# Output projection as four more Strassen units in the blend's block, with the norm's sums behind it

### Which function is being tuned?

```python
merged = sigmoid(ma_raw) * (y_a @ w_proj_a) + sigmoid(mb_raw) * (y_b @ w_proj_b)
x = x + merged @ w_out                 # the output projection
x = _rmsnorm(x, final_norm_w)          # end of the first block
# second block
h = rmsnorm(x, mix_norm)
z = h @ w_in_2                         # q, k, v, index heads, pool inputs
...
m = rmsnorm(mem, mem_norm)             # 256 memory tokens, used later
```

### What was edited?

`w_out` becomes units 16 to 19 of the blend's block, in the same seven-product form, reading `mT`. The residual `xr` is added within the combining steps of VectorE. Unit 15's last combining is split into quarters, each followed by the forms of `mT` that it completes. The memory's squares move to unit 10. ScalarE now weights the output tiles and squares them, VectorE adds the squares, and `follow` runs the first two tiles of the next projection in the same block, the first of them interleaved with the end of unit 19. Seven of the eight tiles of `hT` are scaled at the end of this block, so `mid_stage` scales one. In the opening, `x_first(1)` comes ahead of `x_second(0)`, and the product with the gate moves behind `third(u)`.

```diff
 def blend_unit(u):
     half, n = divmod(u, 8)
-    return half, n // 2 % 2, 2 * (n // 4) + n % 2
+    return (half, 2, n) if u >= BLEND_UNITS else (half, n // 2 % 2, 2 * (n // 4) + n % 2)
...
# tensor
+                def form_ready(u, n):
+                    if kind == 2:
+                        pe.wait_ge(m_formed, (0, 2, 4, 6, 9)[n])
...
                 def x_first(u):
+                    if is_out(u):
+                        pe.wait_ge(posted, 6)
                 def x_second(u):
                     pe.wait_ge(x1_out, u + 1)
+                    if is_out(u):
+                        pe.wait_ge(posted, 8)
...
+                def follow(n, k0, k1):
+                    for k in range(k0, k1):
+                        pe.wait_ge(weighted, k + 1)
+                        ins = nc.tensor.matmul(pX[:, n, :], core.slot(n)[:, k, :], hT[:, k, :], start=(k == 0),
+                                               stop=(k == KT - 1))
...
                 x_first(0)
+                x_first(1)
                 x_second(0)
...
-                for u in range(1, BLEND_UNITS):
-                    x_first(u)
-                    z_first(u)
+                for u in range(1, ALL_UNITS):
+                    if u not in (1, BLEND_UNITS + 1):
+                        x_first(u)
+                    if u != BLEND_UNITS:
+                        z_first(u)
...
                     z_third(u - 1)
                     y_second(u - 1)
+                    if u == BLEND_UNITS:
+                        x_first(u + 1)
+                        z_first(u)
                     y_first(u)
                     x_second(u)
...
+                    if u == 12:
+                        pe.wait_ge(mss_done, 1)
+                        nc.tensor.matmul(pa[:, 0:MEM], core.ones[:], mss, start=True, stop=True).then_inc(msum, 1)
                     z_second(u)
-                z_third(BLEND_UNITS - 1)
-                y_second(BLEND_UNITS - 1)
+                follow(0, 0, 2)
+                z_third(LAST)
+                follow(0, 2, 3)
+                y_second(LAST)
+                follow(0, 3, KT)
+                follow(1, 0, 2)
+                pe.wait_ge(acc_done, KT + 1)
+                nc.tensor.matmul(pb, core.ones[:], accw, start=True, stop=True).then_inc(sum_ready, 1)
+                nc.tensor.matmul(pa, core.ones[:], acc, start=True, stop=True).then_inc(sum_ready, 1)
+                follow(1, 2, KT)
# vector
...
+                    if u == BLEND_UNITS - 1:
+                        dve.wait_ge(posted, 7)
+                        mixed_form(1, 0, 2).then_inc(m_formed, 1)
+                        dve.wait_ge(m_formed, 1)
+                        mixed_form(2, 0, 2)
                     third(u)
-                rest(BLEND_UNITS - 1)
-                gated(BLEND_UNITS - 1)
+                chain(gated_part(u, 1, Q, T))
+                chain(gated_part(u, 0, 0, Q))
+                chain(mixed_form(1, 3, 4))
+                mixed_form(2, 3, 4)
+                rest_21(u)
+                chain(gated_part(u, 0, Q, T))
+                mixed_form(1, 2, 3).then_inc(m_formed, 1)
+                mixed_form(2, 2, 3).then_inc(m_formed, 2)
+                rest_12(u)
+                gated_part(u, 1, 0, Q).then_inc(posted, 1)
+                mixed_form(3, 0, H).then_inc(m_formed, 2)
+                sums_ahead(BLEND_UNITS + 1)
+                second(BLEND_UNITS)
+                mixed_form(4, 0, H).then_inc(m_formed, 3)
+                third(BLEND_UNITS)
+                for u in range(BLEND_UNITS + 1, ALL_UNITS):
+                    second(u)
+                    rest_21(u - 1)
+                    rest_12(u - 1)
+                    if u < LAST:
+                        sums_ahead(u + 1)
...
+                    third(u)
+                    for x in range(2):
+                        squares(2 * (u - 1 - BLEND_UNITS) + x)
...
+                nc.vector.tensor_tensor(lead[0], pX[:, 0, :], rs, ALU.mult)
+                for k in range(scaled):
+                    dve.wait_ge(lead_read, k + 1)
+                    nc.vector.tensor_tensor(hT[:, k], hT[:, k], rs, ALU.mult)
+                dve.wait_ge(lead_read, KT)
+                nc.vector.tensor_tensor(lead[1], pX[:, 1, :], rs, ALU.mult)
# mid_stage
-                for k in range(KT):
+                for k in range(SCALED, KT):      # SCALED = 7
                     nc.vector.tensor_tensor(hT[:, k], hT[:, k], rs1, ALU.mult).then_inc(h_ready, 1)
# build
-            blend_stage(core, yaT, vg, core.xT, gT, mT, xr, [core.first_tiles("w_out", range(4))])
-            residual_norm_stage(core, "w_out", mT, "mix", xr, "final", rs1[:],
...
+            blend_stage(core, yaT, vg, core.xT, gT, mT, xr, memT, rs1[:], y2T[:, 2], [y2T[:, 3], y2T[:, 4]], SCALED)
```

More of the change, by code:

```diff
@@ L854 @@
 BLEND_UNITS = 16
+OUT_UNITS = 4
+ALL_UNITS = BLEND_UNITS + OUT_UNITS
 BLEND_RING = 3
@@ L868, in blend_load, with blend_stage @@
     slot = 4 + 2 * (u % BLEND_RING) + x
-    sp.dma_start(core.W[:, slot, :], core.dram["w_merge"][2 * pair + x, :, kind + 2 * half, :]).then_inc(core.w_in[slot], 16)
+    src = core.dram["w_out"][2 * pair + x] if kind == 2 else core.dram["w_merge"][2 * pair + x, :, kind + 2 * half, :]
+    sp.dma_start(core.W[:, slot, :], src).then_inc(core.w_in[slot], 16)
 def quarter(t, tokens, tile):
     return t[:, tile, 256 * tokens:256 * tokens + 256]
-def blend_stage(core, yaT, vg, uT, gT, mT, xr, ahead=()):
-    nc, dram, hT = core.nc, core.dram, core.hT
+def blend_stage(core, yaT, vg, uT, gT, mT, xr, memT, rs1, rs, lead, scaled):
+    nc, dram, hT, xT = core.nc, core.dram, core.hT, core.xT
     H = KT // 2
     Q = T // 2
+    LAST = ALL_UNITS - 1
     with ExitStack() as ctx:
@@ L887, in sb @@
             return ctx.enter_context(nc.sbuf_tensor("bl_" + name, shape, F32))
-        lw, lbias = sb("ln_w", [P, D]), sb("ln_b", [P, D])
+        lw = sb("ln_w", [P, D])
         st, mv, rstd = sb("stats", [P, NB, 2, 6]), sb("mean_var", [P, NB, 2]), sb("rstd", [P, NB])
-        ws = sb("w_s", [P, HEADS, P])
-        bs, biased = sb("b_s", [P, HEADS * P]), sb("biased", [P, NB, P])
+        room = sb("room", [P, 3 * D + T])
+        take = carve(room[:], 0)
+        ws, bs, lbias, biased = take(HEADS, P), take(HEADS * P), take(D), take(NB, P)
+        again = carve(room[:], 0)
+        sq, acc, accw, mss, mrs = again(2, T), again(T), again(T), again(MEM), again(MEM)
+        msq = flat(core.W[:, 2:4, :]).rearrange("p (k t) -> p k t", t=MEM)
+        wsq, wboth = sb("w_sq", [P, KT]), sb("w_both", [P, KT])
         h_forms, y_forms = sb("h_forms", [P, 3, H, Q]), sb("y_forms", [P, 3, H, Q])
@@ L906, in blend_stage @@
             "x1_out", "c11_out", "u2_out", "u3_out", "c21_out", "c22_out", "c12_out"))
-        summed, h_formed, y_formed = core.sem("weights_summed"), core.sem("h_formed"), core.sem("y_formed")
+        o11_out, u2_res, u3_res, x1_res = (core.sem("bl_" + n) for n in ("o11_out", "u2_res", "u3_res", "x1_res"))
+        summed, h_formed, y_formed, m_formed = (core.sem(n) for n in (
+            "weights_summed", "h_formed", "y_formed", "m_formed"))
         sig_done, posted = core.sem("sig_done"), core.sem("pair_done")
         m_done, y_done, dch = core.sem("mixed_done"), core.sem("y_done"), core.sem("dve_chain")
+        sq_done, acc_done, sum_ready, rs_ready, wb_ready, weighted, lead_done, lead_read = (core.sem("bl_" + n) for n in (
+            "squares", "squares_added", "sums", "rs", "weights", "weighted", "lead", "lead_read"))
+        mem_in, msq_done, mss_done, msum, mrs_ready = (core.sem(n) for n in (
+            "mem_loaded", "mem_squares", "mem_squares_added", "mem_sum", "mem_rs"))
         w0 = list(core.w_n)
@@ L947, in number, with is_out @@
             return 4 * half + pair
+        def is_out(u):
+            return u >= BLEND_UNITS
         with nc.Block() as block:
@@ L952, in _ @@
                 sp.dma_start(lw[:], dram["ln_w"][0:1].partition_broadcast(P)).then_inc(aux, 16)
-                sp.dma_start(lbias[:], dram["ln_b"][0:1].partition_broadcast(P)).then_inc(aux, 16)
-                sp.dma_start(bs[:], dram["b_s"][0:1].partition_broadcast(P)).then_inc(aux, 16)
-                sp.dma_start(ws[:], dram["w_s"][:]).then_inc(aux, 16)
+                sp.dma_start(lbias, dram["ln_b"][0:1].partition_broadcast(P)).then_inc(aux, 16)
+                sp.dma_start(bs, dram["b_s"][0:1].partition_broadcast(P)).then_inc(aux, 16)
+                sp.dma_start(ws, dram["w_s"][:]).then_inc(aux, 16)
                 sp.dma_start(xr[:], dram["xT"][:]).then_inc(x_in, 16)
-                for u in range(BLEND_RING, BLEND_UNITS):
+                for u in range(BLEND_RING, ALL_UNITS):
                     sp.wait_ge(y2_done, u - BLEND_RING + 1)
+                    if u == 10:
+                        sp.dma_start(memT, dram["memT"][:]).then_inc(mem_in, 16)
                     for x in range(2):
                         blend_load(core, sp, 2 * u + x)
-                for issue in ahead:
```

(150 more changed lines are left out.)

86 lines of the change are left out of this document (59 added, 27 removed).

### What did one profiled run look like?

One profiled execution on the slowest core, in us unless ns is written; L12 is line 12 of the kernel. 1 busy time (PEld: TensorE's weight loads), 2 busy tenths in 40 slices (PEclk: granted clock), 3 DMA queues, 4 the chain that ended last, 5 costly groups with the idle time before them and its releaser, 6 DMA issues. The chain is left out here.

```text
span 1531.9 us, 14470 instructions
## 1 busy us (share of the span) xinstructions
PE 1418.7 (93%) x5162; PEld 760.5 (50%) x5162; DVE 820.9 (54%) x1808; ACT 418.4 (27%) x682; POOL 56.4 (4%) x114
## 2 busy tenths in 40 slices
PE   7999999999999999999989999998899795989875
PEld 3455555555555558888854344445444433333321
DVE  5567677676776847776443348965333414211210
ACT  2434444443345315101110133134301430000000
POOL 0000000000000000000000000000000001122211
PEclk9999999999999999999999999999999996999998
DMA  7131111321110114222342121002023468999994
GB/s 283 29 109 55 51 46 42 100 66 55 55 42 28 42 53 154 83 83 83 111 164 79 39 82 55 28 9 83 28 71 143 167 253 341 402 407 407 411 404 131
DMA packets 38056, 201.94 MB, mean 132 GB/s; under 512 B 6880, under 2 KB 8800, under 8 KB 31072
## 3 DMA queue, kind: packets, MB, share of 16 engines
q1 hardware_dynamic: 30688, 186.29, 32.4%
q0 software_dynamic: 4608, 8.40, 2.3%
q10 hardware_dynamic: 2688, 6.29, 1.1%
HBM read 196.77 MB, written 12.58 MB: 137 GB/s over the span
## 5 line engine op out<-in xcount | busy, mean ns | idle before, releaser
L446 PE MATMUL gla_proj<-hT,weight_slots 128*128 128x512 f32 x864 | 378.1, 592 | 1.9 <-DVE hT L809 1.9
L446 PEld LDWEIGHTS gla_proj<-hT,weight_slots 128*128 128x128 f32 x864 | 160.9, 190 | 188.8 <-issue 188.1
L2734 PE MATMUL moe_banks<-weight_slots,moe_room 128*64 128x512 f32 x400 | 91.4, 605 | 12.6 <-DMA weight_slots<-in_w_gu 9.7
L1503 PE MATMUL mid_p_proj<-hT,weight_slots 128*128 128x512 f32 x208 | 94.7, 603 | 2.4 <-DVE hT L1671 2.4
L2886 DVE SCALAR_TENSOR_TENSOR moe_room<-moe_banks,moe_kept,moe_room 128x256 f32<-128x256 f32 x16 | 7.7, 484 | 125.8 <-ACT moe_room L2841 118.8
L600 ACT ACTIVATE gla_level_decay<-gla_level_decay 128x1024 f32<-128x1024 f32 x56 | 59.0, 1057 | 39.4 <-DVE gla_level_decay L729 39.0
L1503 PEld LDWEIGHTS mid_p_proj<-hT,weight_slots 128*128 128x128 f32 x208 | 39.7, 193 | 53.9 <-issue 52.8
L2734 PEld LDWEIGHTS moe_banks<-weight_slots,moe_room 128*64 128x64 f32 x400 | 29.0, 139 | 66.6 <-issue 53.1
L1328 PE MATMUL rn_p_out<-mT,weight_slots 128*128 128x512 f32 x128 | 58.4, 618 | 3.4 <-PEq L949 3.4
L472 PEld LDWEIGHTS gla_level<-gla_level_q,gla_level_k 128*128 128x128 f32 x448 | 55.0, 192 | 11.5 <-issue 11.5
L564 ACT COPY gla_raw<-gla_proj 128x512 f32<-128x512 f32 x38 | 22.4, 590 | 130.6 <-PE gla_proj L446 130.6
(11 more groups left out here) (453 smaller groups left out, 2310.5 us busy)
## 6 DMA issues: line engine op xcount, KB each, us to landing
weight_slots<-in_w_gu SPq DMA_DIRECT2D x25, 2048.0 KB, 27.6
weight_slots<-in_w_dn SPq DMA_DIRECT2D x11, 2048.0 KB, 37.8
weight_slots<-in_w_gla SPq DMA_DIRECT2D x40, 512.0 KB, 3.6
weight_slots<-in_w_merge SPq DMA_DIRECT2D x32, 512.0 KB, 4.2
weight_slots<-in_w_out SPq DMA_DIRECT2D x16, 512.0 KB, 4.1
weight_slots<-in_w_v SPq DMA_DIRECT2D x3, 2048.0 KB, 7.8
hT<-in_w_gu SPq DMA_DIRECT2D x3, 2048.0 KB, 37.0
weight_slots<-in_w_u SPq DMA_DIRECT2D x8, 512.0 KB, 5.9
```

What stands on the lines that cost most here:

```text
L446: last = nc.tensor.matmul(pj[:, n % 2, :], lhsT, rhs, start=(k == 0), stop=(k == KT - 1))
L1503: last = nc.tensor.matmul(pw[:, n % 2, :], a, b, start=(k == 0), stop=(k == KT - 1))
L2734: last = nc.tensor.matmul(pG[rows, e, :], hgT[:, k, rows], core.as_gate_up(at[k // 4])[:, x, k % 4, :], start=(k == 0), stop=(k == KT - 1))
```

### How long did it take before?

| What | Value |
|---|---|
| median of 3 runs | 1533.18 us (1533.16 to 1535.5) |
| profiled execution: own time, span | 1533.7 us, 1531.9 us |
| TensorE matmul busy over the span | 1418.7 us, 93% |
| VectorE / ScalarE busy | 820.9 us / 418.4 us |
| matmuls of `w_out`, busy | 58.4 us, 128 instructions |
| last matmul of the blend starts, first of `w_out` | 776.14 us + 1.89 us, 781.43 us |

### What was predicted before the run?

TensorE was taken to bound the kernel, with slack in VectorE. Savings of 6.8, 3.4 and 3.1 us, less about 1 us of waits, plus about 1 us from opening and next stage, made 13.3 us: 1520 us, range 1516 to 1525.

### Faster or slower?

Faster: a run takes 1.1% less time than it did.

| | before | after |
|---|---|---|
| median | 1533.17 us (1532.66 to 1535.5) | 1515.66 us (1514.87 to 1516.66) |
| span of the profiled execution | 1531.9 us | 1514.9 us |
| TensorE matmul busy | 1418.7 us, 93% | 1408.6 us, 93% |
| VectorE / ScalarE busy | 820.9 / 418.4 us | 839.8 / 424.7 us |

The ratio is 0.9887, 95% interval 0.9876 to 0.9899: 17.5 us less.

What follows compares the result with a forecast made beforehand.

Steps and rivals of the forecast that it cites:

- main sum: Output projection and its boundary: fewer TensorE cycles 6.8 us, boundary idle 3.4 us, low clock behind it 3.1 us, together 13.3 us.
- Seven products instead of eight: Output projection: 128 dense instructions, 55.0 us, become four units of seven groups, 48.2 us; 6.8 us removed.
- The boundary: Block boundary ahead of the output projection: its 3.4 us of idle time goes, and 3.1 us of slow clock behind it.
- low clock behind it: Behind the block boundary: clock at 0.66 for 10 us; first 32 dense instructions 16.8 us, 13.7 at full clock; 3.1 us goes.
- New waits on VectorE: Unit 15: wait for `third(15)` stays at 0.5 to 1 us; units 16 to 19 covered; about 1 us taken off.
- the reordered opening may give 0.5 to 1 us: Opening of the blend: its new order may give 0.5 to 1 us.
- about 1 us from the opening and the next stage together: Blend's opening and the next stage, `mid_stage`: about 1 us gained, which offsets about 1 us of new waits.
- the gap ahead of the next stage: Before `mid_stage`: the 2.4 us gap stays at about 2 us, since its first tile needs no scaling there.

### Why was the prediction right in its main sum and wrong in its size?

**Main cause.** The output projection took 13.9 us less from the blend's last unit to the first matmul of the next stage (86.09 to 72.18 us), of 17.0 us between the two profiled spans. Counted from the starts in the two timelines: 6.6 us are fewer columns (128 dense instructions, 55.0 us, against four units of 12.08 us), 3.6 us the block's boundary (3.40 us of it shown as idle), 3.1 us the stretch behind it at half clock, 0.4 us the memory's sum, which only moved into an earlier unit, 0.6 us a shorter gap ahead of the next stage; 0.4 us went to waits on VectorE. The forecast had 6.8, 3.4 and 3.1 us for the first three, 13.3 us. In the whole time, an eighth product in each new unit cost 5.0 us, TensorE held up ahead of the new units 6.9 us, and the two small edits undone 2.8 us, each tried alone.

**Seven products instead of eight: right.** The forecast took 6.8 us off for them. With an eighth product put into each of the four new units, its result unread, the kernel took 1520.65 us, 5.0 us more than the changed kernel, and in the profile 5.66 of the 6.91 us added came back. The rest, 1.2 us, ran in waits of TensorE for VectorE that the changed kernel still has at the change from the old units to the new. So TensorE sets the pace there, though VectorE is busy 8.6 of 10 us.

**The boundary: right in place.** The forecast gave the idle time 3.4 us and the low clock behind it 3.1 us; it read the clock as 0.66 for 10 us, which is the mean over that stretch: the clock stood at 0.50 for some 6 us. With TensorE held ahead of the first new unit until all of its input was ready, the changed kernel took 1522.6 us, 6.9 us more; a gap of 3.08 us came back, the granted clock fell to 0.50 behind it, and 16 instructions took 5.06 instead of 3.45 us. In the kernel before, 12 unread instructions in the boundary's gap (0.81 us idle instead of 3.40) kept the clock at full, and the next 32 instructions took 13.81 instead of 16.84 us. So it was the idle TensorE, not the table load or the loads of 4 MB that start with the block, as far as one profile of each kernel can show it.

**New waits on VectorE: right in place, too high in the sum.** The forecast was 0.5 to 1 us ahead of the last product of unit 15 that waits for `third`; the profile shows 0.51 us there, and no wait in the last three units. But the forecast took about 1 us off for new waits, though 0.61 us of this one had stood in the kernel before. By the starts 0.4 us were added, most of it ahead of the first product of unit 16 that reads a form of `mT`.

**The step that failed: "the reordered opening may give 0.5 to 1 us", and about 1 us from the opening and the next stage together.** By the traces this term, put at about 1 us, measured 5.2 us: 0.8 us in the opening, 2.1 us in the blend's units 4 and 5, 0.6 us in the gap ahead of the next stage and 1.7 us inside it. It is this term that put the time under the range. Two parts of it:

- The product with the gate, 1.22 us of VectorE, had stood ahead of the step `third` that TensorE waits for, in units 3 to 6. Moved behind it, the waits of 0.91 and 0.70 us in two of these units went, 2.1 us by the starts around them. The forecast named the opening's reorder only and gave this edit nothing. With this edit and the opening's order undone, the kernel took 1518.49 us, 2.8 us more than the changed kernel, and the waits were back at 0.79 and 0.57 us. The 2.1 us are thus shown by that run together with the 0.8 us of the opening, and alone by the trace.
- The next stage ran 1.7 us shorter (156.11 to 154.37 us up to the attention stage), because its first 16 instructions, up to its first sum, took 6.94 us at full clock, not 8.64. The forecast shortened the gap ahead of it by 0.4 us and left the clock as it was. The cause isn't settled. It isn't the shorter gap alone: with all eight tiles scaled in that stage again the gap was 2.44 us as before, and the stage still took 154.39 us. It isn't an earlier fall of the clock either: the kernel before without its earlier fall kept this one (8.60 us), and the changed kernel with an earlier fall and the 2.44 us gap did not get it. In all six kernels with the changed block it was absent in the profiled execution, in both without that block it was there. What in the new block keeps the clock up there, no run has tried.

**A term that no step had: clock falls elsewhere.** The attention stage, whose instructions the change doesn't touch, took 1.6 us more (91.71 to 93.29 us). In the kernel before, a wait of 2.60 us there was followed by a clock of 0.76; after the change the same wait was followed by 1.00, and a fall came 38 us later, where 16 small instructions took 4.53 instead of 2.38 us:

```profile
1101.91 2.38 PE L1994 MATMUL sa_fill<-sa_probsT,v 128*64 128x512 f32 x16 [0.50 <-ACT sa_probsT L2119]
```

```profile
1083.22 4.53 PE L2241 MATMUL sa_fill<-sa_probsT,v 128*64 128x512 f32 x16 [0.45 <-ACT sa_probsT L2366]
```

It isn't one fall that moved: the later one stands in six of the eight kernels profiled, and three of these have the one behind the 2.60 us wait as well. Over the eight this stage took 91.7 to 94.9 us. Nor can the 3.1 us of the boundary's clock be claimed for the whole time: the kernel before with the gap filled took 1531.13 us beside 1532.31, a ratio of 0.9994, interval 0.9981 to 1.0007, which leaves room for 2.9 us less but not for 3.1.

The Trainium skill, in TensorE: Matmul & The Clock Gate, section "What's actually happening", says that the monitor behind the gate runs freely and doesn't start anew with the kernel. By that rule the same gap may or may not bring a fall, by when it comes; the traces agree so far as the same gap of 2.60 us had one in five of the eight kernels and none in three. In two of them, both with TensorE held up ahead of the first new unit, that gap ended at the same point of the span, 1050.5 us: one had the fall and one had not, so the place in the kernel alone doesn't decide it. No run here moved a gap in time and nothing else, so the rule isn't shown as the cause.

**The range.** The forecast's sum was 13.3 us less. The term above adds 4.2 us to it (5.2 against the 1 us that it held), 0.6 us come from new waits of 0.4 instead of 1 us, 0.2 us from the boundary and 0.5 us from the stages behind the attention; 0.2 us go for the columns, 6.6 instead of 6.8, and 1.6 us in the attention stage. That is 17.0 us, as the spans have it; the medians lie 17.5 us apart. The range ended 4 us below the forecast, and the one term took all of that. The two changes of the clock that the forecast didn't have, 1.7 us less in the next stage and 1.6 us more in the attention stage, nearly cancel, which is luck; what is left of the miss is mostly the 2.9 us of the two small edits.

### What carries over to other kernels?

Where an engine waits for one short step of another, look at what that step stands behind in its own queue: moving one instruction of 1.22 us behind it, in four units, gave 2.1 us by the trace. A boundary between blocks is worth its idle time first (3.4 us here), and in place also what follows it at half clock (3.1 us here). But a fall taken away in one stage may be made up for by one in another stage, as in the profile of the kernel before with the gap filled, so it counts in the whole time only once it has been timed. And TensorE's busy share told nothing: it was 93% before and after. The Trainium skill, in Trainium Kernel Development and Optimization, section "Performance Expectations", calls matmul busy time a bad measure of how close a kernel is to roofline. The trace agrees so far as the share stayed while 17.0 us of the span went.

### What did the runs show of the hardware that was not expected?

- The granted clock behind a gap doesn't follow from the gap's length alone. Behind 1.78 and 1.85 us it stayed at full; behind 2.42 us it fell in the kernel before and in it with the boundary filled; behind 2.44 us it stayed up twice, in the changed kernel with all tiles scaled later, with and without an earlier gap; behind 2.24 us it stayed up once, and behind 2.23 us it fell once; behind 3.08 and 3.40 us it fell. Behind a wait of 3.13 to 3.16 us near the end of the experts' stage the clock over the next 6 us was 0.72 in six profiles and 1.00 in two. The clearest case is one wait of 2.60 us in the attention stage, the same in all eight profiles: the clock over the 6 us behind it was 0.53 to 0.72 in five of them and 1.00 in three.
- How long a fall lasts differs too. Behind 3.40 us it cost 3.1 us, behind 3.08 us it cost 1.6 us. Windows of the attention stage, of the kernel before (behind the 2.60 us wait) and then of the changed one (behind the same wait, and some 38 us later):

```profile
1065.00:1070.00 5.00, 4.75 (x18) 2.03 (x18) 2.35 (x8) 2.68 (x7) 0.00 (x0) 0.76 0.00 0
```

```profile
1047.00:1052.00 5.00, 3.92 (x23) 1.85 (x23) 3.03 (x14) 3.53 (x9) 0.00 (x0) 1.00 0.00 0
...
1082.00:1087.00 5.00, 4.47 (x14) 1.93 (x16) 0.03 (x1) 0.48 (x2) 0.00 (x0) 0.50 0.51 195
```

- The kernel before spread over 1528.2 to 1535.5 us, 7 us, in its runs on three occasions, and its granted clock over the span from 0.979 to 0.984 with it; the changed kernel's four runs, all of one occasion, lay within 1.8 us, at 0.982 and 0.983.
